# Weights of a two-layer mixer laid out by column tiles on the host, one transfer per tile

**Profiler page.** How to read it: one execution, slowest core, us unless ns; L and a number is a source line. 1 busy time by engine, 2 the same in 40 slices (tenths; PEclk the granted TensorE clock), 3 DMA queues, 4 the chain that set the end, 5 groups by cost and what they waited for, 6 DMA issues and landing times.

```text
span 5420.8 us, 101481 instructions; the slowest of 8 cores (5369.0 to 5420.8 us)
## 1 busy us (share of the span) xinstructions
PE 4013.4 (74%) x36901; PEld 2005.6 (37%) x37524; DVE 2702.3 (50%) x6113; ACT 1556.6 (29%) x3244; POOL 756.9 (14%) x1029
## 2 busy tenths in 40 slices
PE   2688878877877777775888776666777777777578
PEld 2344434433434443342334333333333333333233
DVE  3466666544444454441546645555554554555244
ACT  2333333323333333320003333332333333333101
POOL 1210101121221212111000021010110101100010
PEclk8799989988988988886999988787887888888699
DMA  9631313354444535435563253131331323321384
GB/s 208 84 43 25 39 24 37 46 64 49 55 59 53 68 42 66 52 50 101 130 127 125 101 60 40 25 35 22 38 42 24 41 30 43 42 30 22 62 155 143
DMA packets 634343, 339.13 MB, mean 63 GB/s; under 512 B 491616, under 2 KB 616832, under 8 KB 625408
## 3 DMA queue, kind: packets, MB, share of 16 engines
q0 software_dynamic: 532752, 170.85, 30.1%
q1 hardware_dynamic: 101104, 161.74, 9.6%
HBM read 431.96 MB, written 71.32 MB: 93 GB/s over the span
## 4 chain that ended last, share of the span: by engine, by line
PE 56%; DVE 16%; issue 12%; ACT 6%; DMA 6%; SPq 2%; POOL 1%; DVEq 1%; another core or an unknown queue 1%; ACTq 0%; POOLq 0%
PE pb L135 38%; DVE big L161 9%; PE pF L135 6%; ACT big L146 6%; PE pBU L135 5%; DVE big L152 4%; PE pFC L135 3%; DMA big<-w_in 3%; PE pBY L135 2%; SPq L182 2%; DMA big<-sgT 1%; DMA big<-w_ada 1%; PE pFC L138 1%; POOL big L182 1%; DVEq L121 1%
## 5 line engine op out<-in xcount | busy, mean ns | idle before, releaser
L135 PE MATMUL pb<-big 128*128 128x512 bf16 (+4 forms) x10094 | 2614.8, 407 | 396.0 <-DMA big<-w_in 153.4
L135 PEld LDWEIGHTS pb<-big 128*128 128x128 bf16 (+2 forms) x10656 | 1006.9, 105 | 1563.3 <-issue 729.9
L182 POOL DMA_DIRECT2D big<-w_in x648 | 482.5, 771 | 3304.0 <-PE pb L135 3303.1
L135 PE MATMUL pBU<-big 64*64 64x64 bf16 (+2 forms) x2560 | 369.6, 225 | 572.7 <-DVE big L161 491.1
L135 PE MATMUL pF<-big 64*64 64x64 bf16 (+2 forms) x11214 | 565.4, 231 | 17.1 <-DVE big L152 9.9
L146 ACT ACTIVATE big<-pb 128x512 f32<-128x512 f32 (+1 forms) x456 | 220.8, 484 | 1229.6 <-PE pb L135 1216.7
L135 PEld LDWEIGHTS pBU<-big 64*64 64x64 bf16 (+2 forms) x2560 | 187.6, 105 | 1011.2 <-issue 969.0
L152 DVE TENSOR_TENSOR big<-big 128x512 bf16<-128x512 f32 (+9 forms) x800 | 464.9, 581 | 140.4 <-ACT big L146 93.1
L146 ACT ACTIVATE big<-big 128x512 bf16<-128x512 f32 (+5 forms) x536 | 322.5, 632 | 694.0 <-DVE big L152 295.6
L146 ACT ACTIVATE big<-pFC 128x512 bf16<-128x512 f32 (+1 forms) x655 | 375.5, 594 | 253.6 <-PE pF L135 173.1
L146 ACT ACTIVATE big<-pb,dcs 128x512 f32<-128x512 f32 x393 | 262.7, 685 | 646.1 <-PE pb L135 646.1
(11 more groups left out here) (121 smaller groups left out, 2657.4 us busy)
## 6 DMA issues: line engine op xcount, KB each, us to landing
big<-w_in POOLq DMA_DIRECT2D x648, 128.0 KB, 4.5
big<-x SPq DMA_DIRECT2D x32, 1024.0 KB, 8.4
big<-w_ada POOLq DMA_DIRECT2D x256, 128.0 KB, 5.0
sgT<-big SPq DMA_DIRECT2D x192, 128.0 KB, 1.9
big<-sgT SPq DMA_DIRECT2D x192, 128.0 KB, 3.6
big<-w_ada POOLq DMA_DIRECT2D x32, 512.0 KB, 43.2
big<-w_out POOLq DMA_DIRECT2D x32, 512.0 KB, 19.8
xmid<-big SPq DMA_DIRECT2D x16, 1024.0 KB, 4.8
```

The costliest lines, as they stand in the source:

```text
L135: return self._on(self.e.matmul(out, lhsT, rhs, start=start, stop=stop))
L182: return self._on(self.e.dma_start(out=out, in_=in_))
```

**Old kernel.**

| what | before |
|---|---|
| time, median of 3 runs | 5431.45 us (5415.07 to 5676.92) |
| profiled execution: own time | 5422.34 us |
| profiled execution: span of the slowest core | 5420.8 us (cores 5369.0 to 5420.8) |
| TensorE busy | 4013.4 us, 74% of the span |
| VectorE busy | 2702.3 us, 50% |
| ScalarE busy | 1556.6 us, 29% |
| GpSimd busy, nearly all of it issuing loads | 756.9 us, 14% |
| packets of the weights' queue (GpSimd) | 532752, 170.85 MB written, 30.1% of 16 engines' span |
| packets of the other load and store queue (SyncE) | 101104, 161.74 MB written, 9.6% |

**Reference program.**

```python
cond = jax.nn.silu(c)
for l in range(DEPTH):
    mod = cond @ w_ada[l] + b_ada[l]                       # 2048 x 6144
    shift, scale, gate = jnp.split(mod, 3, axis=-1)
    h = rmsnorm(x, g_pre[l]) * (1.0 + scale[:, None]) + shift[:, None]
    proj = h @ w_in[l]                                     # 2048 x 10368
    u_a, z_a, shifted, gate_a, gate_b = jnp.split(proj, split_in, axis=-1)
    y_a = ...   # causal pooling of u_a, times w_pool, silu(z_a)
    y_b = ...   # token shift, decay, RWKV-7 recurrence, silu(z_b)
    merged = (jax.nn.sigmoid(gate_a) * (y_a @ w_br_a[l])   # 1024 x 2048
              + jax.nn.sigmoid(gate_b) * (y_b @ w_br_b[l]))
    out = merged @ w_out[l]                                # 2048 x 2048
    x = x + gate[:, None] * rmsnorm(out, g_post[l])
```

**Modification.** The host lays each weight matrix out by tiles of columns: for w_ada and w_in one tile is 128 columns, and partition p holds the 16 pieces of 128 numbers that it needs one behind the other, 8 KB. For w_br (w_br_a above w_br_b) and w_out a tile is 512 columns, 32 KB per partition. A tile of w_in or w_ada was loaded by four transfers with 512 runs of 512 bytes each; now one transfer loads it with 128 runs of 8 KB. In the first stage, the merge and the output the number of transfers stays; their runs were 2 KB and are 8 KB. `wch` has another order of its axes, and the matmuls that read it follow. Waits on a tile's fourth transfer become waits on its only one.

```diff
-    w_ada = din("w_ada", [2, D, 3 * D])
-    w_in = din("w_in", [2, D, NIN])
+    w_ada = din("w_ada", [2, 48, 128, 2048])
+    w_in = din("w_in", [2, 81, 128, 2048])
...
-    w_bra = din("w_br_a", [2, 1024, D])
-    w_brb = din("w_br_b", [2, 1024, D])
-    w_out = din("w_out", [2, D, D])
+    w_br = din("w_br", [2, 4, 128, 8192])
+    w_out = din("w_out", [2, 4, 128, 8192])
...
-    def wtile(src, c0, wd, q4):
-        v = src.rearrange("(kt p) n -> p kt n", p=128)
-        return v[:, q4 * 4:(q4 + 1) * 4, c0:c0 + wd]
+    def flat(t):
+        return t.rearrange("p a b -> p (a b)")
...
-        wch = [A.take([128, 16, 512], BF16) for _ in range(3)]
+        wch = [A.take([128, 4, 16, 128], BF16) for _ in range(3)]
...
-            for q4 in range(4):
-                e.dma(Ph0.wch[s][:, q4 * 4:(q4 + 1) * 4, :], wtile(w_ada[0], cg * 512, 512, q4)).then_inc(*dm("l_wch%d" % s, cg, q4))
+            for j in range(4):
+                e.dma(flat(Ph0.wch[s][:, j, :, :]), w_ada[0, 4 * cg + j]).then_inc(*dm("l_wch%d" % s, cg, j))
...
     def load_p(e, m, p, ni):
-        for q4 in range(4):
-            e.dma(m.pw[ni][:, q4 * 4:(q4 + 1) * 4, :], wtile(w_in[m.l], WBASE[NAMES[ni]] + p * 128, 128, q4)).then_inc(
-                *dm("l_pw%d" % ni, m.l, p, q4))
+        e.dma(flat(m.pw[ni]), w_in[m.l, WBASE[NAMES[ni]] // 128 + p]).then_inc(*dm("l_pw%d" % ni, m.l, p))
...
         s = i % 3
-        for q4 in range(4):
-            e.dma(m.dw[s][:, q4 * 4:(q4 + 1) * 4, :], wtile(src, c0, 128, q4)).then_inc(*dm("l_dw%d" % s, m.l, i, q4))
+        e.dma(flat(m.dw[s]), src).then_inc(*dm("l_dw%d" % s, m.l, i))
...
-                e.wait_ge(*at("l_dw%d" % (i % 3), l, i, 3))
+                e.wait_ge(*at("l_dw%d" % (i % 3), l, i))
...
     def load_o(e, m, n):
         for q4 in range(4):
-            e.dma(m.wo[n][:, q4 * 4:(q4 + 1) * 4, :], wtile(w_out[m.l], n * 512, 512, q4)).then_inc(*dm("l_wo%d" % n, m.l, q4))
+            e.dma(flat(m.wo[n][:, q4 * 4:(q4 + 1) * 4, :]), w_out[m.l, n, :, q4 * 2048:(q4 + 1) * 2048]).then_inc(*dm("l_wo%d" % n, m.l, q4))
...
+def _tiles(w, wd):
+
+    l, k, n = w.shape
+    v = np.asarray(w, np.float32).reshape(l, k // 128, 128, n // wd, wd)
+    return np.ascontiguousarray(v.transpose(0, 3, 2, 1, 4)).reshape(l, n // wd, 128, (k // 128) * wd)
```

More of the change, by code:

```diff
@@ L535, in ph0_pe @@
                 for kt in range(NKT):
-                    i = e.mm(BU[:, c:c + 1], Ph0.wch[s][:, kt, j * 128:(j + 1) * 128], condT[:, kt:kt + 1], kt == 0, kt == NKT - 1)
+                    i = e.mm(BU[:, c:c + 1], Ph0.wch[s][:, j, kt, :], condT[:, kt:kt + 1], kt == 0, kt == NKT - 1)
             i.then_inc(*up("pe_ada", cg))
@@ L686, in prelude_pool @@
         e.dma(m.lw[64:128, :], w_au[l]).then_inc(*dm("l_lw", l, 1))
-        for q4 in range(4):
-            e.dma(m.dw[0][:, q4 * 4:(q4 + 1) * 4, :], wtile(w_in[l], LO0, 128, q4)).then_inc(*dm("l_dw0", l, "lo", q4))
+        e.dma(flat(m.dw[0]), w_in[l, LO0 // 128]).then_inc(*dm("l_dw0", l, "lo"))
         if l == 1:
@@ L708, in load_d @@
         if kind == "a":
-            src, c0 = w_ada[a], b * 128
+            src = w_ada[a, b]
         else:
-            src, c0 = w_in[m.l], {"u": U0 + (2 * a + b) * 128, "z": ZA0 + (2 * a + b) * 128, "g": GA0 + a * 128}[kind]
+            src = w_in[m.l, {"u": U0 // 128 + 2 * a + b, "z": ZA0 // 128 + 2 * a + b, "g": GA0 // 128 + a}[kind]]
         s = i % 3
-        for q4 in range(4):
-            e.dma(m.dw[s][:, q4 * 4:(q4 + 1) * 4, :], wtile(src, c0, 128, q4)).then_inc(*dm("l_dw%d" % s, m.l, i, q4))
+        e.dma(flat(m.dw[s]), src).then_inc(*dm("l_dw%d" % s, m.l, i))
     def prelude_pe(e, m):
         l = m.l
-        e.wait_ge(*at("l_dw0", l, "lo", 3))
+        e.wait_ge(*at("l_dw0", l, "lo"))
         for tb in range(4):
@@ L799, in dense_pe @@
             if kind in ("P", "Pc"):
-                e.wait_ge(*at("l_pw%d" % b, l, a, 3))
+                e.wait_ge(*at("l_pw%d" % b, l, a))
             elif kind == "w":
@@ L1669, in load_ab @@
         s = cgp % 2
[L1670 to L1675, removed]
+        for q4 in range(4):
+            e.dma(flat(m.wab[s][:, q4 * 4:q4 * 4 + 4, :]), w_br[m.l, cgp, :, q4 * 2048:(q4 + 1) * 2048]).then_inc(*dm("l_wab%d" % s, m.l, cgp, q4))
     def load_o(e, m, n):
         for q4 in range(4):
-            e.dma(m.wo[n][:, q4 * 4:(q4 + 1) * 4, :], wtile(w_out[m.l], n * 512, 512, q4)).then_inc(*dm("l_wo%d" % n, m.l, q4))
+            e.dma(flat(m.wo[n][:, q4 * 4:(q4 + 1) * 4, :]), w_out[m.l, n, :, q4 * 2048:(q4 + 1) * 2048]).then_inc(*dm("l_wo%d" % n, m.l, q4))
     def merge_pool(e, m):
@@ L1995 @@
     shared = {
-        "w_ada": np.ascontiguousarray(inp["w_ada"], np.float32),
-        "w_in": np.ascontiguousarray(inp["w_in"], np.float32),
+        "w_ada": _tiles(inp["w_ada"], 128),
+        "w_in": _tiles(inp["w_in"], 128),
         "w_pool": np.ascontiguousarray(inp["w_pool"], np.float32),
@@ L2002 @@
         "w_mv_up": np.ascontiguousarray(inp["w_mv_up"], np.float32),
-        "w_br_a": np.ascontiguousarray(inp["w_br_a"], np.float32),
-        "w_br_b": np.ascontiguousarray(inp["w_br_b"], np.float32),
-        "w_out": np.ascontiguousarray(inp["w_out"], np.float32),
+        "w_br": _tiles(np.concatenate([inp["w_br_a"], inp["w_br_b"]], axis=1), 512),
+        "w_out": _tiles(inp["w_out"], 512),
         "cols": cols,
```

**Predicted.** Where the change acts most, layer 0's main stage, the prediction took TensorE as the bound, waiting for a weight tile at nearly every gate column. 125 + 10 + 15 - 20 = 130 us off some 5430 gave 5302 us, range 5230 to 5390.

**After the run.** Run time went down by 1.1%.

The changed kernel takes 5361.07 us (median of 4 runs, 5357.51 to 5364.15). Its ratio to the kernel before is 0.9885, 95% interval 0.9858 to 0.9913: about 62 us less, or 1.15%. Executions in which one die ran at a lower clock are left out of every ratio here, and such a die out of every mean over cores.

What follows compares the result with a forecast made beforehand.

Steps and rivals of the forecast that it cites:

- the 125 us for the gate columns: Main stage of layer 0: 25 shorter waits of TensorE on weight tiles plus faster matmuls behind them save 125 us.
- The first part of this term: Gate columns, layer 0: each wait of about 5 us shrinks to 1 or 2, 25 times 3.5 us.
- one sampled column: Gate column, layer 0: 10.5 us from GpSimd's first issue to TensorE's use, to become about 6.5 us.
- The second part of the same term, slowed matmuls: Gate columns, layer 0: matmuls slowed behind each wait cost about 1.5 us more, saved 25 times.
- The merges: Start of each merge: neutral, since long weight runs may hold up the activations' short ones.
- The first stage: First stage, where TensorE waits 97.8 us for w_ada: 15 us saved, as runs were 2 KB already and x competes.
- The starts of the two layers: Starts of both layers: some 10 us saved.
- VectorE was to take back 20 us: VectorE's chains come next and take back perhaps 20 us of the saving.
- faster by over 2%: Whole kernel: chance 0.62 for this outcome, 0.34 for within 2%, 0.04 for slower by over 2%.

**Why the prediction was right in kind and wrong in size.**

The forecast was 5302 us, 130 us less than before; measured were about 62 us less. The way was right, and so was the place: the change acts on the main stage of layer 0, where TensorE waits for one weight tile per gate column. That stage gave 54.6 us of the 62 (2329.7 to 2275.1, mean of four cores).

**The main cause of the measured outcome.** A gate tile is only asked for when the buffer's last user is done, and TensorE stands still from then until it lands, but for a few small matmuls. The change shortens that way from 7.5 to 5.8 us (from the first issue to the first matmul, mean of the medians of four cores). TensorE's waits on these tiles fell by 35 us on one core (88.3 to 53.4) and by 39 on another (94.7 to 56.0), and that is most of the 41 and 44 us by which the stretch of the gate columns became shorter there. It takes both parts of the change, the shorter issue (2.97 to 0.53 us) and the shorter time for which a tile keeps the transfer engines busy (5.5 to 3.0 us): with four transfers of long runs the main stage of layer 0 gained 18.5 us, with one transfer of short runs 10.9, with both 54.6.

**The step that failed: the 125 us for the gate columns.** The first part of this term was 25 waits, each shorter by 3.5 us, 87.5 us in all. For it the prediction took 10.5 us from issue to use of one sampled column and set 6.5 us against it. The landing after the change was sized well, even a little too long: issue to use is 5.8 us. The start was not: the sampled column was the slowest of 25 on its core, whose median was 8.4 us, and nearly 0.4 us of these 8.4 is a matmul that the trace lacks; on four cores without such gaps the medians were 7.5 in the mean. The way became 1.7 us shorter and not 4. The mean wait fell from 3.7 to 2.5 us on one core and from 3.8 to 2.5 on another, not from 5 to 1 or 2, so the waits gave 35 to 39 us of the 87.5. The prediction had the sign of it at hand: its sampled wait was 7.93 us long, and it put the others at about 5.

**The second part of the same term, slowed matmuls.** The prediction gave each column another 1.5 us, 37.5 us in all, for matmuls that would no longer start slowly. Hardly any of it came: TensorE was busy for 4.5 and 5 us less in the stretch of the gate columns on these two cores. Behind a wait, 8 matmuls still take 3.57 us against 1.90, at a granted clock of 0.50 (1.2 GHz), behind a wait of 0.80 us as behind one of 4 us, and on one core even in the three gate columns that had lost their wait (3.35 to 3.57 us). A shorter wait does not buy the clock back here. When every gate tile was asked for a whole column earlier, and the w_ada columns between the gate columns were pulled apart, the waits were gone altogether, the granted clock of the stretch rose from 0.90 to 0.94, and the stage lost another 100.6 us. That kernel's stage is 155 us shorter than before (2329.7 to 2174.5): the forecast's 125 us is nearer to the price of removing the waits than to that of shortening them.

**The merges.** The prediction called them neutral, since long weight runs may hold up the activations' short ones. They do, and it is not neutral: the first wait of layer 1's merge, on yabT (the branch outputs that it reads back), went from 25.8 to 48.5 us on core 0, of which some 11 us are made good by a later wait that falls away. The two merge and output stretches grew by 12.0 us together. With the merge and output weights back in the old layout they were 16.5 us shorter, and the wait was 25.75 us again; the total (ratio 0.9875 against 0.9885) does not tell the two kernels apart. The Trainium skill ("DMA: Bandwidth & Descriptors", section "Queues, rings and completion order") says that a transfer engine takes turns between the queues it has work for, a packet at a time. The trace agrees as far as it goes: 1 KB runs of one queue beside runs that became four times as long in another came later; turns themselves are not seen in it.

**The small terms.** The first stage was given 15 us and gained 3.4: its runs went from 2 KB to 8 KB, but the waits on w_ada stayed at 90.8 us of 97.8. In its first 180 us the 16 transfer engines moved 188 GB/s before and after (core 1) and were busy for 0.97 and 0.88 of the time; what holds the rate there was not tried. The starts of the two layers were given 10 us; the longest wait on w_in at the start of layer 0 went from 25.8 to 25.1 us, nearly nothing, though the part of that stage ahead of the gate columns became 1 to 8 us shorter, why is open. VectorE was to take back 20 us and took none: the waits on it in the stretch of the gate columns went from 200 to 197 us on core 1. The main stage of layer 1, which the forecast left out but for its start, lost 16.1 us on cores 0 to 3 and 2.5 on cores 4 to 7; why is open.

**The range** of 5230 to 5390 us held the time, but in part by luck: the term for the gate columns was nearly three times too large, and the other stages' gains and losses were not those forecast. The chance of 0.62 for faster by over 2% rested on the one column.

**What to carry to other kernels.**

Before one sampled wait is multiplied by its count, divide the total of the waits by their number and look at the spread of what makes them: here the median of 8.4 us in place of the sampled 10.5 would have taken some 50 us off the forecast. Count the matmuls of the sample too: 7 where 8 belong is a gap in the trace, and it lengthens the wait that is read. A load that was issued only when its consumer was about to need it was cured here by asking for it earlier, with the buffers there were; faster transfers only shortened the wait, and what followed it (matmuls at the lower clock) stayed nearly in full. And longer runs on one queue were paid for here by short runs on another that share the engines, so change the layout of those weights that are waited for, and look at what else loads beside the others.

**What the runs showed of the hardware.**

GpSimd's issue time grows slowly with the runs of a transfer: 0.53 us for 128 runs, 0.74 for 512 and 1.14 for 2048 in these traces, so one transfer of 2048 runs is issued in well under half the time of four of 512. The Trainium skill ("DMA: Bandwidth & Descriptors", section "Anatomy of one DMA — SWDGE (gpsimd) path") calls the making of descriptors a small, variable part of a transfer's fixed cost and says that many can be emitted before it shows. The trace agrees in part: sixteen times the runs cost one transfer 0.61 us more. Four issues in a row cost 2.97 us, but most of that was hidden behind the landing of short runs: with one issue of 1.14 us in their place, issue to use fell by only about 0.2 us in the mean of two cores.

A tile of 1 MB in float32, converted to bf16 on the way, kept the 16 transfer engines busy for 5.5 us with runs of 512 bytes, 3.7 us with runs of 2 KB and 3.0 us with runs of 8 KB. These are shares of their time on one core, from 1010 to 2450 us, per tile loaded.
